# Other SBUF places for the high and low halves of a split-float32 decoder trunk's activations

**Profiler page.** The page is one execution under the profiler, slowest core; times in us unless marked ns, Lnnn a source line. Parts: engine busy times, 40 slices in busy tenths (PEclk is TensorE's granted clock), DMA queues, the critical chain, the costliest instruction groups (busy, mean ns, idle before and its releaser), DMA issues.

```text
span 1091.1 us, 19370 instructions
## 1 busy us (share of the span) xinstructions
PE 1077.3 (99%) x8599; PEld 1046.3 (96%) x8599; DVE 703.8 (65%) x770; ACT 545.5 (50%) x635; POOL 1.6 (0%) x13
## 2 busy tenths in 40 slices
PE   9999999999999999999999999999999999999997
PEld 8999999999999999999999999999999899999986
DVE  6856654588996777655546755654568867665552
ACT  5644343467564765343544644343475766444431
POOL 0000000000000000000000000000000000000000
PEclk9999999999999999999999999999999999999999
DMA  9666556857751545564554655555553244666451
GB/s 315 194 193 184 179 174 167 163 112 182 156 163 39 155 155 171 177 192 148 178 180 127 219 180 168 183 173 178 162 179 117 78 155 156 192 193 206 143 173 39
DMA packets 173072, 180.02 MB, mean 165 GB/s; under 512 B 7508, under 2 KB 165804, under 8 KB 172988
## 3 DMA queue, kind: packets, MB, share of 16 engines
q1 hardware_dynamic: 172668, 177.66, 54.1%
q10 hardware_dynamic: 320, 1.11, 0.3%
HBM read 177.05 MB, written 1.71 MB: 164 GB/s over the span
## 4 chain that ended last, share of the span: by engine, by line
PE 88%; DVE 7%; ACT 2%; DMA 2%; issue 1%; SPq 0%; ACTq 0%; DVEq 0%
PE ps L1800 23%; PE ps L1801 23%; PE ps L1802 23%; PE ps L1905 5%; PE ps L1890 2%; PE ps L1889 2%; PE ps L1888 2%; PE ps L2030 2%; PE ps L1872 2%; PE ps L1834 1%; PE ps L1837 1%; PE ps L1838 1%; DVE w_lo L1179 1%; DVE hT L1228 1%; DMA a_dram<-dN 1%
## 5 line engine op out<-in xcount | busy, mean ns | idle before, releaser
L1800 PE MATMUL ps<-u,w_hi 128*128 128x272 f32 (+1 forms) x1648 | 473.6, 287 | 2.1 <-DVE w_lo L1179 1.8
L1801 PE MATMUL ps<-u,w_hi 128*128 128x272 f32 (+1 forms) x1648 | 470.0, 285 | 0.0
L1802 PE MATMUL ps<-u,w_lo 128*128 128x272 f32 (+1 forms) x1648 | 469.7, 285 | 0.0
L1179 DVE TENSOR_TENSOR w_lo<-raw,w_hi 128x2048 fp32r<-128x2048 f32 (+2 forms) x167 | 369.5, 2236 | 106.0 <-ACT w_hi L717 106.0
L717 ACT ACTIVATE w_hi<-raw 128x2048 fp32r<-128x2048 f32 (+2 forms) x167 | 310.8, 1871 | 162.2 <-PE ps L1802 140.0
L1800 PEld LDWEIGHTS ps<-u,w_hi 128*128 128x128 f32 x1648 | 310.4, 188 | 4.2 <-ACT yT L846 1.4
L1801 PEld LDWEIGHTS ps<-u,w_hi 128*128 128x128 f32 x1648 | 310.4, 188 | 0.3
L1802 PEld LDWEIGHTS ps<-u,w_lo 128*128 128x128 f32 x1648 | 310.1, 188 | 0.0
L1800 PE MATMUL ps<-hid,w_hi 128*128 128x272 f32 x528 | 151.3, 286 | 0.0
L1801 PE MATMUL ps<-hid,w_hi 128*128 128x272 f32 x528 | 151.3, 286 | 0.0
L1802 PE MATMUL ps<-hid,w_lo 128*128 128x272 f32 x528 | 151.3, 286 | 0.0
(11 more groups left out here) (345 smaller groups left out, 1045.2 us busy)
## 6 DMA issues: line engine op xcount, KB each, us to landing
raw<-ffn_w_up SPq DMA_DIRECT2D x44, 1024.0 KB, 5.4
raw<-ffn_w_gate SPq DMA_DIRECT2D x43, 1024.0 KB, 5.3
raw<-ffn_w_down SPq DMA_DIRECT2D x24, 896.0 KB, 4.9
raw<-ffn_w_down SPq DMA_DIRECT2D x20, 1024.0 KB, 5.1
raw<-ab_w_in SPq DMA_DIRECT2D x16, 1024.0 KB, 14.6
raw<-cd_w_in SPq DMA_DIRECT2D x9, 1024.0 KB, 5.5
raw<-ab_w_out SPq DMA_DIRECT2D x4, 1024.0 KB, 7.0
raw<-cd_w_out SPq DMA_DIRECT2D x4, 1024.0 KB, 5.1
```

Source lines behind the costliest of these rows:

```text
L1179: dve.tensor_tensor(dst, src, w_hi[:, n % NW, 0:rows(n) * CB].bitcast(F32), ALU.subtract)\
L1800: pe.matmul(o, wh, rhs_hi[:, kk, tok], start=first and kk == 0, stop=False)
L1801: pe.matmul(o, wh, rhs_lo[:, kk, tok], start=False, stop=False)
L1802: ins = pe.matmul(o, wl, rhs_hi[:, kk, tok], start=False, stop=last and kk == rows(n) - 1)
```

**Starting point.**

| | before |
|---|---|
| median of 3 runs | 1092.85 us |
| lowest, highest | 1092.79, 1097.5 us |
| the profiled execution's own time | 1092.85 us |
| its span, mean granted TensorE clock | 1091.1 us, 0.998 |
| PE busy | 1077.3 us (99%) |
| PEld busy (weight loads) | 1046.3 us (96%) |
| DVE busy | 703.8 us (65%) |
| ACT busy | 545.5 us (50%) |
| matmuls | 8599 |
| shares of the chain that ended last | PE 88%, DVE 7%, ACT 2%, DMA 2%, issue 1% |

**Reference program.**

```python
D_MODEL, SEQ, DEPTH, N_META, D_FF = 1024, 256, 2, 16, 2816

def reference(x, meta_tokens, norm_gains, ffn_w_gate, ffn_w_up, ffn_w_down, ...):
    h = jnp.concatenate([meta, x], axis=1)                       # 272 tokens
    for i in range(DEPTH):
        g = norm_gains[i]
        y = swiglu(rms_norm(h, g[0]), ffn_w_gate[i, 0], ffn_w_up[i, 0], ffn_w_down[i, 0])
        h = h + 0.5 * rms_norm(y, g[1])
        u = rms_norm(h, g[2])
        if i % 2 == 0:
            y = mixer_ab(u, ...)     # retention + gated DeltaNet: u @ w_in, heads, mixed @ w_out
        else:
            y = mixer_cd(u, ...)     # windowed attention + stick-breaking: the same frame
        h = h + rms_norm(y, g[3])
        y = swiglu(rms_norm(h, g[4]), ffn_w_gate[i, 1], ffn_w_up[i, 1], ffn_w_down[i, 1])
        h = h + 0.5 * rms_norm(y, g[5])
    return h[:, N_META:]
```

**Change tried.** The two halves of an activation now share a row of 576 elements (2304 bytes): the high part from element 0, the low part from element 288, that is 1152 bytes on. Before, the area of u begins 64 bytes past a multiple of 256 and that of the hidden layer does too. After, the area of u begins 128 bytes past one and that of the hidden layer at one, and to that `U_AT[k]` or `HID_AT[f]` bytes are added. Both row pitches, 1280 and 2304, are multiples of 256, so all rows of a tile start alike. Worked out from the allocations, in bytes past a multiple of 256 (the 64 bytes of the skipped tokens in sub-layer 5 counted in):

| operand | before, high / low | after, high / low |
|---|---|---|
| u, k = 0 | 64 / 64 | 128 / 0 |
| u, k = 1 | 64 / 64 | 0 / 128 |
| u, k = 2 | 64 / 64 | 64 / 192 |
| u, k = 3 | 64 / 64 | 192 / 64 |
| u, k = 4 | 64 / 64 | 128 / 0 |
| u, k = 5 | 192 / 192 | 128 / 0 |
| hidden, f = 0 | 64 / 64 | 0 / 128 |
| hidden, f = 1 | 64 / 64 | 64 / 192 |
| hidden, f = 2 | 64 / 64 | 128 / 0 |

The small constants (`gains`, `w_ba`, `small` and others) get tiles of their own instead of the row ends, and `h_tok`, used at the very end, lies behind the hidden tile. No instruction is added or taken away. `mix_hi` and `mix_lo`, the retention heads' output of sub-layer 1, keep their row pitch of 1088 bytes and their starts: rows 0 to 3 at 64, 128, 192 and 0, in both kernels.

```diff
@@ -46,11 +46,10 @@
 NDOWN = NBLK * NT
 LAST_ROWS = ((0, 4), (4, 8), (8, 12), (12, 16), (16, 19), (19, 22))
 BANK = 512
-ROW = 320
-SPARE = 288
-PLACE = 64
-U_AT = (0, 0, 0, 0, 0, 64)
-HID_AT = (0, 0, 0, 64)
+ROW = 576
+LOW = 288
+U_AT = (0, 128, 192, 64, 0, 192)
+HID_AT = (0, 64, 128, 192)
 LN_HALF = float(np.log(0.5))
 LN_QSCALE = float(-0.5 * np.log(128.0))
 
@@ -175,51 +174,50 @@
         raw = sb("raw", [NR, RAW])
         w_lo = at("w_lo", [P, NR, RAW], F32R, ring)
         w_hi = sb("w_hi", [NW, RAW], F32R)
-        ss = sb("ss", [T])
-        rstd = sb("rstd", [2, T])
-        u_place = place[0]
-        assert u_place % 256 == PLACE
-        u_room = sb("u_room", [2, KD, ROW], F32R)
-
-        def parts(name, rows_, where, shift):
-
-            both = at(name, [P, 2 * rows_ * ROW], F32R, where)[:, :].rearrange("p (z k c) -> p z k c", z=2, c=ROW)
-            cols = slice(shift // 4, shift // 4 + T)
-            return both[:, 0, :, cols], both[:, 1, :, cols]
-
-        inputs = [parts(f"u_{k}", KD, u_place, shift) for k, shift in enumerate(U_AT)]
-        spare = at("spare", [P, 2 * KD, ROW], F32, u_place)[:, :, SPARE:ROW]
         hT = sb("hT", [KD, T])
         yT = sb("yT", [KD, T])
+        u_place = place[0]
+        sb("u_room", [KD * ROW + max(U_AT) // 4], F32R)
+
+        def high_low(name, rows_, where):
+
+            both = at(name, [P, rows_ * ROW], F32R, where)[:, :].rearrange("p (k c) -> p k c", c=ROW)
+            return both[:, :, 0:T], both[:, :, LOW:LOW + T]
+
+        inputs = {where: high_low(f"u_{where}", KD, u_place + where) for where in dict.fromkeys(U_AT)}
+        ss = sb("ss", [T])
         lnv = sb("lnv", [T])
+        rstd = sb("rstd", [2, T])
         ident = sb("ident", [P])
         ones = sb("ones", [P])
-        w_ba, gains = spare[:, 0:KD, :], spare[:, KD:KD + 3, :]
-        small = [spare[:, KD + 3 + n // 2, n % 2 * 16:n % 2 * 16 + 3 * HG] for n in range(8)]
-        singles = spare[:, 2 * KD - 1, :]
-        group_sum, head_of, dt4, alog4, out_norm = (singles[:, c0:c0 + n] for c0, n in
-                                                    ((0, 2 * HG), (8, HG), (12, HG), (16, HG), (20, 1)))
+        gains = sb("gains", [12 * KD])
         masks = sb("masks", [N_MASKS, P])
         center = sb("center", [P])
+        head_of = sb("head_of", [HG])
         convw = sb("convw", [4 * 12])
+        w_ba = sb("w_ba", [KD, TAIL])
+        group_sum = sb("group_sum", [2 * HG])
+        dt4 = sb("dt4", [HG])
+        alog4 = sb("alog4", [HG])
+        out_norm = sb("out_norm", [1])
 
         scratch = place[0]
         gates = sb("gates", [2, 2, T])
         prod = sb("prod", [2, 2, T])
         y_sq = at("y_sq", [P, 2, 2, T], F32, scratch)
-        h_tok = at("h_tok", [P, 2, D], F32, place[0])
         h_sq = sb("h_sq", [KD // 2, 2, T])
         arena = place[0]
-        hid_place = arena + (PLACE - arena) % 256
-        hid_end = hid_place + 2 * KF * ROW * 4
-        hidden = [parts(f"hid_{f}", KF, hid_place, shift) for f, shift in enumerate(HID_AT)]
+        hid_place = arena + (-arena) % 256
+        hid_end = hid_place + KF * ROW * 4 + max(HID_AT)
+        hidden = {where: high_low(f"hid_{where}", KF, hid_place + where) for where in dict.fromkeys(HID_AT)}
         x_tok = at("x_tok", [P, 3, D], F32, arena)
         g_tok = at("g_tok", [12 * KD, P], F32, arena + 3 * D * 4)
         cw_tok = at("cw_tok", [4 * 12, P], F32, arena + 3 * D * 4 + P * 4)
-        g_row = at("g_row", [P, D], F32, hid_end)
-        y_sums = at("y_sums", [P, 2, 2], F32, hid_end + D * 4)
-        y_root = at("y_root", [P, 2], F32, hid_end + D * 4 + 64)
-        assert hid_end + D * 4 + 128 <= nc.sbuf_usable_end
+        h_tok = at("h_tok", [P, 2, D], F32, hid_end)
+        g_row = at("g_row", [P, D], F32, hid_end + 2 * D * 4)
+        y_sums = at("y_sums", [P, 2, 2], F32, hid_end + 3 * D * 4)
+        y_root = at("y_root", [P, 2], F32, hid_end + 3 * D * 4 + 64)
+        assert hid_end + 3 * D * 4 + 128 <= nc.sbuf_usable_end
         y_tok = yT[:, :, :].rearrange("p m t -> p (m t)")[:, 0:2 * D].rearrange("p (t c) -> p t c", c=D)
         y_sq_tok = y_sq[:, :, :, :].rearrange("p a b t -> p (a b t)")[:, 0:2 * BANK]            .rearrange("p (t c) -> p t c", c=BANK)
 
@@ -232,6 +230,7 @@
         beta9 = sb("beta9", [9])
         g9 = sb("g9", [9])
         gc9 = sb("gc9", [9])
+        small = sb("small", [8, 3 * HG])
         r9 = sb("r9", [9])
         dlast = sb("dlast", [8])
         egl = sb("egl", [HG])
@@ -533,7 +532,7 @@
         def gain(layer, s, m):
 
             g = (layer * 6 + s) * KD + m
-            return gains[:, g // 32, g % 32:g % 32 + 1]
+            return gains[:, g:g + 1]
 
         def norm_of(k):
...
@@ scalar, vector and tensor blocks, alike in each @@
             for k, (kind, b, layer, f) in enumerate(subs):
-                u_hi, u_lo = inputs[k]
-                hid_hi, hid_lo = hidden[min(f, 3)]
+                u_hi, u_lo = inputs[U_AT[k]]
+                hid_hi, hid_lo = hidden[HID_AT[f % 4]]
...
```

More of the change, by code:

```diff
@@ L918, in ab @@
                 act.wait_ge(s_x, 1)
[L919 to L922, removed]
+                step.done(act.activation(small[:, 2, :], small[:, 1, :], ACT.Exp, scale=-1.0))
+                step.done(act.activation(small[:, 2, :], small[:, 2, :], ACT.Ln, bias=1.0))
+                act.activation(small[:, 3, 0:HG], alog4[:, :], ACT.Exp)
+                act.activation(small[:, 4, :].rearrange("p (t h) -> p t h", h=HG), ba[:, :, 0:HG], ACT.Exp, scale=-1.0)\
                     .then_inc(s_xe, 1)
@@ L1274, in ab @@
             def ab(k, b):
-                sm = [small[n][:, :].rearrange("p (t h) -> p t h", h=HG) for n in range(8)]
+                sm = [small[:, n, :].rearrange("p (t h) -> p t h", h=HG) for n in range(8)]
                 to = {"gq": gq, "gk": gk, "gv": gv, "rk": rk, "rq": rq, "rv": rv, "rg": rg, "gz": gz}
@@ L1442, in ab @@
                                             dt4[:, :].unsqueeze(1).to_broadcast([P, 3, HG]), ALU.add))
-                dve.scalar_tensor_tensor(small[1][:, :], small[0][:, :], -1.0, small[0][:, :], ALU.mult, ALU.max)\
+                dve.scalar_tensor_tensor(small[:, 1, :], small[:, 0, :], -1.0, small[:, 0, :], ALU.mult, ALU.max)\
                     .then_inc(s_x, 1)
@@ L1451, in ab @@
                 dve.wait_ge(s_xe, 1)
-                step.done(dve.scalar_tensor_tensor(small[5][:, :], small[0][:, :], 0.0, small[2][:, :], ALU.max, ALU.add))
-                step.done(dve.scalar_tensor_tensor(sm[6], sm[5], -1.0, small[3][:, 0:HG].unsqueeze(1).to_broadcast([P, 3, HG]),
+                step.done(dve.scalar_tensor_tensor(small[:, 5, :], small[:, 0, :], 0.0, small[:, 2, :], ALU.max, ALU.add))
+                step.done(dve.scalar_tensor_tensor(sm[6], sm[5], -1.0, small[:, 3, 0:HG].unsqueeze(1).to_broadcast([P, 3, HG]),
                                                    ALU.mult, ALU.mult))
-                step.done(dve.tensor_scalar(small[4][:, :], small[4][:, :], 1.0, None, ALU.add))
-                step.done(dve.reciprocal(small[7][:, :], small[4][:, :]))
+                step.done(dve.tensor_scalar(small[:, 4, :], small[:, 4, :], 1.0, None, ALU.add))
+                step.done(dve.reciprocal(small[:, 7, :], small[:, 4, :]))
                 for to_, n in ((g9, 6), (beta9, 7)):
-                    dve.tensor_copy(to_[:, 0:8], small[n][:, 0:8])
-                    step.done(dve.tensor_tensor(small[n][:, 8:12], small[n][:, 8:12], head_of[:, :], ALU.mult))
-                    ins = dve.tensor_reduce(to_[:, 8:9], small[n][:, 8:12], AX.X, ALU.add)
+                    dve.tensor_copy(to_[:, 0:8], small[:, n, 0:8])
+                    step.done(dve.tensor_tensor(small[:, n, 8:12], small[:, n, 8:12], head_of[:, :], ALU.mult))
+                    ins = dve.tensor_reduce(to_[:, 8:9], small[:, n, 8:12], AX.X, ALU.add)
                     if to_ is g9:
@@ L1730, in _ @@
             dve.wait_ge(s_gT, 1)
-            dve.tensor_copy(gains, ps[:, 0, 0:12 * KD].rearrange("p (r c) -> p r c", c=32)).then_inc(s_gains, 1)
+            dve.tensor_copy(gains[:, :], ps[:, 0, 0:12 * KD]).then_inc(s_gains, 1)
             for g in range(2):
@@ L1769, in _ @@
                         w = w_ba[:, :, 0:2 * HG]
-                        dve.tensor_tensor(w, w, over(gains[:, g0 // 32, g0 % 32:g0 % 32 + KD], [P, KD, 2 * HG]), ALU.mult)\
+                        dve.tensor_tensor(w, w, over(gains[:, g0:g0 + KD], [P, KD, 2 * HG]), ALU.mult)\
                             .then_inc(s_wba, 1)
```

**Outcome.** Run time went up by 0.63%.

The changed kernel takes 1100.22 us (median of 8 runs, 1099.68 to 1104.07) against 1092.82 us before (8 runs). The ratio is 1.0063, with a 95% interval of 1.0047 to 1.0080: slower by about 7 us. The profiled execution took 1099.96 us; its span is 1098.2 us against 1091.1.

A forecast was written before the change was run, and what follows sets the result against it. TensorE was taken to bound the kernel, so only a matmul's own time could move the end: 1092.85 + 16.4 (4832 matmuls times 3.4 ns) = 1109 us. It predicted 1108 us, between 1089 and 1124, slower 0.65.

The forecast's parts named there:

- its sum gave 16.4: Sub-layers 0 to 4: 4832 matmuls no longer starting at 64, times 3.4 ns, make 16.4 us of loss.
- TensorE bounds the kernel and only a matmul's own time can move the end: First feed-forward sub-layer: TensorE busy all 80.00 us, 651 matmuls, one per 122.9 ns; their number and shapes stay.
- No wait on another engine is there to be filled or lengthened: First feed-forward sub-layer's window: TensorE, busy for all 80.00 us, has no waits that the change could alter.
- The rows at 64 are fast, those at 128, 192 and 0 slow: Retention output: three matmuls take 0.37 us for row 0 at 64, 0.38 us for each of rows 1 to 3.
- The penalty is 3.4 ns a matmul: Matmuls no longer starting at 64: 126.7 against 122.9 ns gives 3.8 ns, taken as 3.4 because of rounding.
- 4832 matmuls pay, those of a half at 64 do not: Sub-layers 0 to 4: only matmuls no longer starting at 64 cost more, 1584 + 864 + 528 + 1232 + 624 = 4832.
- Nothing for the last sub-layer: Sub-layer 5: 256-column reads from 192 before, at 116.3 ns, from 128 and 0 after; no change counted.
- The strongest case on the other side was unlike halves reading better: Sub-layers 0 to 4: halves 128 bytes apart save 3 ns on 4832 matmuls, giving 1078 us; faster 0.17.

**Why the prediction was right in direction and wrong in size.**

The prediction said 1108 us, 1089 to 1124; 1100.2 was measured, against 1092.8 before. It forecast a loss of 15 us (its sum gave 16.4); the measured one is 7.4.

The main cause: what changed is how far the activations' starts (the moving operand) stand from the weights' starts (the stationary one), and that distance bears on how closely matmuls follow each other. The pace, here and below, is the mean distance from one matmul's start to the next. Before, all of u and the hidden rows of 272 columns start 64 bytes below the weights, modulo 256, and the pace is 123.34 ns. With the weights alone moved by 64 bytes, the activations untouched, it is 126.66 ns and the kernel takes 1109.9 us (a single run). With weights and activations both moved by 64 bytes it is 123.34 ns again and 1092.1 us (ratio 1.0005, 0.9995 to 1.0015). In the changed kernel the distances of the halves differ from -64, or one of them does, and the stages of 272 columns run at 124.4 to 126.7 ns. Below, 128 / 0 means that the high half starts 128 bytes past a multiple of 256 and the low half at one.

Point by point:

- *TensorE bounds the kernel and only a matmul's own time can move the end.* Right: PE is busy 99% in both kernels, the granted clock is 1.00 in the compared windows, and the loss shows as 645 matmuls for 651 in the same 80 us of the first sub-layer. "No wait on another engine is there to be filled or lengthened" missed a little: in the first mixer some 1.3 us of the loss was absorbed, as TensorE's waits for VectorE's weight split fell from 1.8 to 0.4 us.
- *The rows at 64 are fast, those at 128, 192 and 0 slow*, as read from four rows of the retention output. Right at 272 columns for weights at 128 only. The step read a rule on one operand's start where the rule is on two. The retention rows could not show it, since all of them meet weights with one start. The direction came out right because the change leaves the weights at 128.
- *The penalty is 3.4 ns a matmul.* This is the term that was mis-sized: the 7.4 us spread over the 4832 matmuls of the prediction is 1.5 ns each. The 3.4 came from rows of three matmuls each, whose start changes from row to row (over all such rows the mean distances in the trace are 126.8 ns at 128, 124.8 at 192 and 127.3 at 0). Long stages settle elsewhere: with both halves at 128 at 125.33 ns, at 192 or 0 at 126.66 (the kernel with these starts took 1106.0 us). And the changed kernel has unlike halves (the high and the low half at different starts), for which nothing in the profile before gave a pace: four of its six feed-forward stages of 272 columns run at 124.4 to 124.5 (+1.1 ns), the other two at 126.65 and 125.93, the mixers at 125.2 to 125.6.
- *4832 matmuls pay, those of a half at 64 do not.* Wrong as a count. With the high half left at 64 and only the low half moved, the mean of all three matmuls rose by 1.0 to 1.1 ns in every stage of 272 columns, and the kernel took 1098.9 us. It made hardly a difference whether the low half stood at 128, 192 or 0.
- *Nothing for the last sub-layer.* It gave 1.06 ns x 960 = 1.0 us back: its 256-column reads at 128 / 0 run at 116.72 ns, those at 192 / 192 at 117.78. The output projection of sub-layer 4, also 256 columns, gave 2.22 ns x 96 = 0.2 us back.
- *The strongest case on the other side was unlike halves reading better.* They do in one respect: at 272 columns 124.46 ns is less than the 125.33 or 126.66 of halves that start alike at 128, 192 or 0. Only the layout of before, at distance -64, is faster still.

The sum of the loss, from the paces of the seven long stages: 1008 x 1.12 + 528 x 3.31 + 960 x 1.12 + 528 x 1.10 + 960 x 1.12 + 528 x 2.59 - 960 x 1.06 = 6.0 us; the second mixer's matmuls at +1.8 ns add 0.6 and its output projection takes 0.2 off. The rest of the 7.1 us by which the span grew was not broken down; the first tiles of the stages are not in these counts.

Two rivals are out. Laying the high and low rows alternately in memory, starts kept, gave 1.0003 of the time before (0.9991 to 1.0016). Traffic of other engines or of the DMA does not show: in the windows compared the distances repeat in a short cycle to within 1 ns while VectorE, ScalarE and the DMA come and go.

The paces by distance, activations' start less weights' start, modulo 256, both halves alike (in brackets, activations at / weights at):

| distance | 272 columns, ns | 256 columns, ns |
|---|---|---|
| -64 | 123.34 (64 / 128 and 128 / 192) | 113.34 (128 / 192) |
| 0 | 125.33 (128 / 128) | 120.00 and 119.99 (128 / 128 and 192 / 192) |
| +64 | 126.66 (192 / 128) | 117.78 and 117.77 (192 / 128 and 0 / 192) |
| 128 | 126.66 (0 / 128 and 64 / 192) | 118.67 (0 / 128) |

Wherever two pairs of places have one distance, they agree to 0.01 ns; the others were seen with one pair. The 113.34 and 118.67 are from one stretch of 96 matmuls each. The order depends on the row's length: level starts (0) are second best at 272 columns and the worst at 256. And -64 is not the best for every matmul. In the last down projection the weights move, 512 columns at a time, and the activations are stationary: with moving less stationary start at -64 (128 / 192) it runs at 233.34 ns, at 0 (192 / 192, the kernel with the weights alone moved) at 226.85.

The kernel before was thus not at its best either: its last sub-layer reads at +64 (activations at 192, weights at 128), where 113.34 instead of 117.78 ns on 960 matmuls would be worth some 4.3 us, an estimate that no run tested.

What stays open is what happens inside. No run varied a start by less than 64 bytes, or the PSUM bank that is written. Taken together, a dependence on the distance and not on either place points to the reading of the moving operand and the weight load that runs beside it; that is an inference, as no run took the weight load away. The Trainium skill (TensorE: Matmul & The Clock Gate, "Step-by-step: what each phase is for") says that the streaming operand and the weight load have two independent read ports. No run here shows the ports, but the pace at one and the same shape went from 123.34 to 126.66 ns when only the weights' place was changed, so independent ports do not mean that the two starts can be chosen freely. The Trainium skill (TensorE: Matmul & The Clock Gate, "Wait — 56ns, not 53.3ns?") has N / 2.4 GHz + 2.5 ns for the distance of back-to-back matmuls, from which the estimate for 272 columns is 115.8 ns; this case's traces have 123.3 to 126.7 ns for its stream with a weight load before every matmul, and the measurement decides.

Open too is which steady pace an unlike layout falls into. In one and the same run the layout 128 / 0 goes at 124.5 ns, and after other matmuls have broken the stream at 125.9; with two hidden tiles' places exchanged both stages came out at 124.4 ns, where 126.65 and 125.93 had been. In the exchanged kernel the first of these stages followed a stage of its own layout at 124.5 ns and kept that pace; in the changed kernel neither followed its own layout. That what ran before picks the pace is an inference from this; no run says how.

**What to carry to other kernels.**

In a stream bound by TensorE in which each matmul has its own weight load, look at the distance between matmul starts, not at the durations, and at where both operands start modulo 256 bytes: a move of 64 bytes of one of them was worth 3.3 ns in 123 at 272 columns, 1.6% of this kernel, and 6.7 ns in 120 at 256 columns. Tune the distance between moving and stationary operand, anew for each row length and for swapped roles (64 bytes below was best at 272 and 256 columns, but level starts beat it at 512), and move both together; and expect that allocating some small tile ahead of one of them changes it. Do not take a steady pace from a few matmuls whose neighbours have another layout: here that gave 3.4 ns where the long stages of the changed kernel paid mostly 1.1.

**What the runs showed of the hardware.**

- The pace of a stage is exact: 370.0 ns for three matmuls of 272 columns in all six feed-forward stages of 272 columns of three kernels (before, halves interleaved, everything moved by 64 bytes), with a granted clock of 1.00.
- At 272 columns it has steps: 370.0, 373.4, 376.0, 377.8 and 380.0 ns for three. The single triples go round in cycles of one to ten in the windows compared (378, 382, 378, 382 with the weights alone moved by 64 bytes), and a cycle runs on through tiles of seven rows and of eight, so it is not tied to the row being read.
- One layout has more than one steady pace (373.4 and about 377.7 ns for three in sub-layer 4 of the changed kernel, with activations and weights at the same places modulo 256).
- At 256 columns the three take 340.0 ns with the activations 64 bytes below the weights and 360.0 with both starts level, at the same granted clock of 1.00.
